# Two routings of the expert layer moved into the output stages of both mixers, with three smaller moves

## What was changed

In both output stages tile 1 is modulated, transposed and multiplied with the queries of heads 0 and 1 (class `Front`), and the first two groups are routed there; `peer` starts with their experts known. The prompt's tile is put last in layer 0, and its transposed tiles and output banks are doubled. In layer 1 tiles 3 and 4 get other banks for transposes and outputs, and the prompt scan's small inputs are loaded one stage earlier, in `project_second`. The V rows of one of the four deferred heads beside the projection (16 sums) go to the scan.

```diff
 def mixer_output(nc, m, a):
...
-            tile(0)
-            with pe.Fori(1, NT) as t:
-                tile(t)
+            turn(0)
+            output(0, 0)
+            turn(1)
+            output(0, 1)
+            output(1, 0)
+            turn(2)
+            output(1, 1)
+            front.transpose(pe)
+            output(2, 0)
+            front.queries(pe)
+            turn(3)
+            output(2, 1)
+            front.scores(pe)
+            output(3, 0)
+            turn(4)
+            output(3, 1)
+            output(4, 0)
+            output(4, 1)
...
             head_norm(0)
             head_norm(1)
-            dve.wait_ge(loaded, 16 * 4)
-            residual(0, 0)
-            with dve.Fori(2, NT) as t:
-                head_norm(t)
-                residual(t - 1, 1)
-            residual(NT - 1, 1)
+            residual(0)
+            dve.wait_ge(rest.sem, rest.at(0, "done"))
+            front.prepare(dve)
+            head_norm(2)
+            residual(1)
+            head_norm(3)
+            residual(2)
+            head_norm(4)
+            front.routes(dve, passed)
+            residual(3)
+            residual(4)
...
+class Front:
...
+    def queries(self, pe):
+        pe.wait_ge(self.copied, 1)
+        pe.wait_ge(self.keys_in, 48)
+        for R in range(2):
+            for p in range(2):
+                for k in range(KD):
+                    mm = pe.matmul(self.m.ps[:, self.bank + R, p * P:(p + 1) * P],
+                                   query_weights(self.m)[R][:, k, p * P:(p + 1) * P], self.xT[:, k, :],
+                                   start=k == 0, stop=k == KD - 1)
+            mm.then_inc(self.pe.sem, 1)
...
+    def routes(self, dve, passed):
+        for R in range(2):
+            for k in range(14):
+                routing_step(dve, self.m, self.b, self.layer, self.route, self.act_scores, self.act_exp, passed, R, R, k)
...
 def peer(nc, m, a, layer):
...
-            for n in range(3):
+            for n in range(T0, 3):
                 prepare(n)
-            for k in range(14):
-                route_piece(0, k)
+            if not fronted:
+                for k in range(14):
+                    route_piece(0, k)
             for r in range(TOPK):
                 dot(0, r)
-                if r < 14:
+                if r < 14 and not fronted:
                     route_piece(1, r)
...
 class Beside:
...
-        for r in range(TOPK + 4):
+        for r in range(TOPK):
+            if r < self.carried:
+                row_v(r)
+            row_u(r)
+        for r in range(TOPK, TOPK + 4):
             row_u(r)
         for i in range(self.count * TOPK):
-            row_v(i)
+            if i + self.carried < self.sums:
+                row_v(i + self.carried)
...
 def project_second(nc, m, a, tiles):
...
-    TANH_AFTER = [3, 8, 13, 18]
+    TANH_AFTER = [3, 8, 14, 21]
...
+            if not together:
+                w2, bg, nw = scan_in
+                for d in range(2):
+                    sp.dma_start(w2[d], a["gla_w_gate2"][d]).then_inc(scan_loaded, 16)
...
 def gla_scan(nc, m, a, rounds):
...
-                row_work(4 if is_first(i) else 3)
+                row_work(5 if is_first(i) else 4)
...
-                row_work(2)
+                row_work(3)
...
 def output_beside_prompt_scan(nc, m, a):
...
-            for k in range(2, N):
-                turn(k)
-                for n in range(2):
-                    output(k, n)
+            turn(2)
+            output(2, 0)
+            turn(3)
+            output(2, 1)
+            output(3, 0)
+            turn(4)
+            front.transpose(pe)
+            output(3, 1)
+            front.queries(pe)
+            output(4, 0, range(KD // 2))
+            front.scores(pe)
+            output(4, 0, range(KD // 2, KD))
+            output(4, 1)
...
-            for k in range(3, N):
-                head_norm(k)
-                residual(k - 1)
-            residual(N - 1)
+            head_norm(3)
+            head_norm(4)
+            residual(2)
+            front.prepare(dve)
+            residual(3)
+            front.routes(dve, passed)
+            residual(4)
```

More of the change, by code:

```diff
@@ L835, in layer_norm_sqrt, with mixer_output @@
     act.activation(m.stat[:, 14:15], m.stat[:, 14:15], ACT.Sqrt).then_inc(act_order.sem, 1)
-def mixer_output(nc, m, a, layer):
-    w = a[("mlstm_w_out", "gla_w_out")[layer]].rearrange("(k p) n -> p k n", p=P)
-    norm_w = a[("mlstm_norm_w", "gla_norm_w")[layer]]
+def mixer_output(nc, m, a):
+    layer, N = 0, NT
+    order = [1, 2, 3, 4, 0]
+    w, norm_w = a["mlstm_w_out"].rearrange("(k p) n -> p k n", p=P), a["mlstm_norm_w"]
     W = m.wrk[:, 0:KD * D].rearrange("p (k n) -> p k n", k=KD)
-    nw = m.qk[:, 0:D]
-    z = m.big[:, NT * NP_:NT * NP_ + D]
+    nw, z = row_of(m.big, 13), row_of(m.big, 15)
+    turned = [m.yT[:], row_of(m.big, 12).rearrange("p (k n) -> p k n", k=KD)]
+    out_bank = [2, 6]
     st6 = m.stat[:, 16:40]
-    mv = m.scr[:, 0:8].rearrange("p (h s) -> p h s", h=NH)
-    var = m.scr[:, 8:12]
+    mv = m.stat[:, 40:48].rearrange("p (h s) -> p h s", h=NH)
+    var = m.stat[:, 48:52]
+    n_norm = HV // norm_w.shape[0]
+    pair_at = lambda b: m.ps[:, b:b + 2, :].rearrange("p b n -> p (b n)")
     with Stage(nc, f"out{layer}") as st:
-        head = Order(st.sem("head"), "b0 b1 b2 b3 a0 a1 a2 a3 sq ms eps rstd n0 n1 n2 n3 weighed gated")
+        head = Order(st.sem("head"), "b0 b1 b2 b3 a0 a1 a2 a3 eps rstd n0 n1 n2 n3 weighed gated")
         rest = Order(st.sem("rest"), "scaled added " + NORM + " done")
@@ L855, in mixer_output @@
         loaded, transposed, copied, product = (st.sem(n) for n in ("loaded", "transposed", "copied", "product"))
-        passed, norm_loaded, next_in = (st.sem(n) for n in ("passed", "norm_loaded", "next_in"))
+        passed, norm_loaded = st.sem("passed"), st.sem("norm_loaded")
         w_loaded = [st.sem("w_loaded0"), st.sem("w_loaded1")]
+        front = Front(m, st, layer)
         block = st.block()
@@ L861, in _ @@
         def _(sp):
-            for h in range(HV // norm_w.shape[0]):
+            for h in range(n_norm):
                 s = norm_w.shape[0]
@@ L867, in _ @@
             sp.dma_start(W[:, :, HALF:D], w[:, :, HALF:D]).then_inc(w_loaded[1], 16)
[L869 to L875, removed]
@@ L876, in _ @@
-            sp.dma_start(sub_keys(m), a["subkeysT"][layer]).then_inc(next_in, 16)
-            sp.wait_ge(next_in, 112)
-        n_norm = HV // norm_w.shape[0]
+            front.load(sp, a)
+            front.loaded(sp)
         @block.tensor
         def _(pe):
[L883 to L889, removed]
-                tr.then_inc(transposed, 1)
-                if not first:
-                    pe.wait_ge(rest.sem, rest.at(t - 1, "scaled"))
-                pe.wait_ge(copied, t + 1)
-                for n in range(2):
[L895 to L901, removed]
-            tile(0)
-            with pe.Fori(1, NT) as t:
-                tile(t)
@@ new lines, in turn, with output @@
+            def turn(k):
+                pe.wait_ge(head.sem, head.at(k, "gated"))
+                if k > 0:
+                    pe.wait_ge(copied, k)
+                for c in range(KD):
+                    tr = pe.transpose(m.ps[:, c // 4, (c % 4) * P:(c % 4 + 1) * P], m.y[:, c * P:(c + 1) * P], m.ident)
+                tr.then_inc(transposed, 1)
+            def output(k, n):
+                if n == 0:
+                    pe.wait_ge(copied, k + 1)
+                    if k >= 2:
+                        pe.wait_ge(rest.sem, rest.at(k - 2, "scaled"))
+                if k == 0:
+                    pe.wait_ge(w_loaded[n], 16)
+                for c in range(KD):
+                    mm = pe.matmul(m.ps[:, out_bank[k % 2] + n, :], turned[k % 2][:, c, :], W[:, c, n * HALF:(n + 1) * HALF],
+                                   start=c == 0, stop=c == KD - 1)
+                if n == 1:
+                    mm.then_inc(product, 1)
@@ L911, in sqrt_head, with evacuate @@
                 act.activation(var, var, ACT.Sqrt).then_inc(head_act.sem, 1)
[L913 to L918, removed]
+            def evacuate(k):
+                act.wait_ge(transposed, k + 1)
+                if k >= 2:
+                    act.wait_ge(product, k - 1)
+                act.copy(turned[k % 2].rearrange("p k n -> p (k n)"), pair_at(0)).then_inc(copied, 1)
@@ L920, in _ @@
             sqrt_head(0)
             evacuate(0)
[L922 to L926, removed]
+            sqrt_head(1)
+            evacuate(1)
+            layer_norm_sqrt(act, m, rest, rest_act, 0)
+            sqrt_head(2)
+            evacuate(2)
+            front.copy_turned(act)
+            layer_norm_sqrt(act, m, rest, rest_act, 1)
@@ L928, in _, with head_norm @@
+            sqrt_head(3)
+            front.copy_queries(act)
+            evacuate(3)
+            layer_norm_sqrt(act, m, rest, rest_act, 2)
+            sqrt_head(4)
+            front.copy_scores(act, 0)
```

(252 more changed lines are left out.)

333 lines of the change are left out of this document (148 added, 185 removed).

## The computation

```python
D_MODEL, PEER_HEADS, PEER_NKEYS, PEER_KDIM, PEER_TOPK = 1024, 8, 128, 256, 16

def mixer_end(x, gate_row, hs, norm, o, w_out, g, b):          # as both mixers and the trunk do it
    y = (act(o) * norm(hs)) @ w_out
    return layer_norm(DEEPNORM_ALPHA * x + gate_row * y, g, b)

def peer_ffn(x, w_q, subkeys, u_tab, v_tab):                    # x is modulated: x * (1 + scale) + shift
    ...
        qh = _f32(xt @ w_q).reshape(PEER_TBLOCK, PEER_HEADS, 2, PEER_HALF)
        s = jnp.einsum('thpd,hpnd->thpn', qh, _f32(subkeys))
        v_top, i_top = lax.top_k(s, PEER_TOPK)
        cand = (v_top[:, :, 0, :, None] + v_top[:, :, 1, None, :]).reshape(...)
        sc, pos = lax.top_k(cand, PEER_TOPK)
        eidx = jnp.take_along_axis(cidx, pos, axis=-1).reshape(PEER_TBLOCK, PEER_HEADS * PEER_TOPK)
        gate = jax.nn.softmax(sc, axis=-1).reshape(PEER_TBLOCK, PEER_HEADS * PEER_TOPK)
        act = jax.nn.gelu(_f32(jnp.einsum('td,ted->te', xt, u_tab[eidx])))
        return jnp.einsum('te,ted->td', (gate * act).astype(xt.dtype), v_tab[eidx])
```

## The kernel as it stood

| what | value |
|---|---|
| time, median of 3 runs | 4434.9 us (4434.51 to 4436.19) |
| the profiled execution's time | 4431.07 us |
| its span | 4428.9 us |
| busy, TensorE / VectorE / ScalarE / GpSimd | 80% / 69% / 17% / 57% |
| mean granted TensorE clock | 0.933 of full speed |
| DMA busy, by 40 slices of 110.7 us | 6731239999999999999976534999999999999998 |
| one U row on VectorE (L1474) | 1219 ns, 1184 of them |
| one V row on TensorE (L1213) | two weight loads and four matmul records of 128x512 for 1024 columns |

### One profiled run, no edit

The page is one execution under the profiler, slowest core; times in us unless marked ns, Lnnn a source line. Parts: engine busy times, 40 slices in busy tenths (PEclk is TensorE's granted clock), DMA queues, the critical chain, the costliest instruction groups (busy, mean ns, idle before and its releaser), DMA issues. The chain is left out here.

```text
span 4428.9 us, 41652 instructions
## 1 busy us (share of the span) xinstructions
PE 3522.2 (80%) x11702; PEld 1754.0 (40%) x11702; DVE 3060.8 (69%) x7290; ACT 740.2 (17%) x2084; POOL 2518.7 (57%) x2589
## 2 busy tenths in 40 slices
PE   5987758888788888877956675887888888888876
PEld 3446534334344334422435343433333333333332
DVE  3754578767777777866778456766766767666776
ACT  0011111111111111111015131111111111111221
POOL 0000027767767777775754102776777777777775
PEclk8988879999999999999977877999999999999999
DMA  6731239999999999999976534999999999999998
GB/s 243 252 127 19 109 119 409 405 403 406 400 404 406 401 402 405 398 409 352 394 295 226 194 122 158 409 408 405 404 407 403 404 403 402 406 403 406 403 403 346
DMA packets 453088, 1491.63 MB, mean 337 GB/s; under 512 B 49860, under 2 KB 71236, under 8 KB 452612
## 3 DMA queue, kind: packets, MB, share of 16 engines
q0 software_dynamic: 368640, 1342.34, 77.1%
q1 hardware_dynamic: 80068, 138.34, 9.3%
q10 hardware_dynamic: 4160, 8.39, 0.6%
HBM read 1484.07 MB, written 4.82 MB: 336 GB/s over the span
## 5 line engine op out<-in xcount | busy, mean ns | idle before, releaser
L1474 DVE SCALAR_TENSOR_TENSOR wrk<-wrk,ps 128x1024 f32<-128x1024 f32 x1184 | 1441.7, 1219 | 792.7 <-DMA wrk<-in_peer_u,route_gate 791.9
L1332 POOL DMA_INDIRECT wrk<-in_peer_u,route_gate x1184 | 1129.1, 954 | 732.7 <-DVE route_gate L1467 359.0
L1213 PE MATMUL ps<-mod,diag 128*128 128x512 f32 x1152 | 566.4, 616 | 150.4 <-DMA mod<-in_peer_v,route_gate 150.0
L1341 POOL DMA_INDIRECT mod<-in_peer_v,route_gate x584 | 565.6, 968 | 178.9 <-issue 161.7
L1213 PE MATMUL ps<-mod,y 128*128 128x512 f32 x1184 | 528.1, 595 | 20.0 <-DMA mod<-in_peer_v,route_gate 19.8
L1213 PE MATMUL ps<-lnw,y 128*128 128x512 f32 x592 | 339.2, 727 | 222.6 <-ACT y L1279 222.3
L1213 PEld LDWEIGHTS ps<-mod,diag 128*128 128x128 f32 x1152 | 197.6, 189 | 512.0 <-DMA mod<-in_peer_v,route_gate 363.9
L1341 POOL DMA_INDIRECT lnw<-in_peer_v,route_gate x292 | 279.4, 957 | 206.4 <-DVE route_gate L1461 118.7
L1213 PE MATMUL ps<-big,diag 128*128 128x512 f32 x576 | 285.5, 618 | 100.9 <-DMA big<-in_peer_v,route_gate 100.9
L1213 PEld LDWEIGHTS ps<-mod,y 128*128 128x128 f32 x1184 | 217.1, 190 | 281.9 <-issue 217.7
L1341 POOL DMA_INDIRECT big<-in_peer_v,route_gate x292 | 275.8, 944 | 89.1 <-issue 71.7
(11 more groups left out here) (499 smaller groups left out, 4252.6 us busy)
## 6 DMA issues: line engine op xcount, KB each, us to landing
wrk<-in_gla_w_in SPq DMA_DIRECT2D x12, 2048.0 KB, 13.6
wrk<-in_peer_u,route_gate POOLq DMA_INDIRECT x1184, 9.4
big<-in_peer_w_q SPq DMA_DIRECT2D x16, 1024.0 KB, 16.6
mod<-modulation_rows SPq DMA_DIRECT2D x22, 512.0 KB, 6.8
lnw<-in_ada_w SPq DMA_DIRECT2D x14, 768.0 KB, 6.0
mod<-in_ada_w SPq DMA_DIRECT2D x40, 256.0 KB, 3.3
qk<-in_ada_w SPq DMA_DIRECT2D x13, 768.0 KB
mod<-in_ada_w SPq DMA_DIRECT2D x13, 768.0 KB, 6.0
```

The costliest lines, as they stand in the source:

```text
L1213: mm = pe.matmul(m.ps[:, b + h, :], diag[r], ring_v[r % RV][:, h * HALF:(h + 1) * HALF], start=r == 0 and i % 2 == 0, stop=r == on_pe(i) - ...
L1332: pool.indirect_dma_start(ring_u[r % RU], None, u, bass.IndirectOffsetOnAxis(ap=expert_slot(m, slot_at[work[i]])[:, r:r + 1], axis=0)).the ...
L1341: pool.indirect_dma_start(ring_v[r % RV], None, v, bass.IndirectOffsetOnAxis(ap=expert_slot(m, slot_at[work[i]])[:, r:r + 1], axis=0)).the ...
L1474: dve.scalar_tensor_tensor(out=ring_u[r % RU], in0=ring_u[r % RU], scalar=1.0, in1=xm_ps, op0=ALU.mult, op1=ALU.mult, accum_out=act_u[i % ...
```

## Measured

New time over old: 0.9949, so faster.

The kernel after takes 4411.1 us (median of 6 runs, 4408.3 to 4414.2) where the kernel before takes 4434.7 us; the ratio is 0.9949 with a 95% interval of 0.9937 to 0.9961, so it is about 23.6 us faster. Its profiled execution has a span of 4409.3 us.

The account below looks back on a forecast made before the run. The expert stages were taken as bound by DMA, so the start of the gathers counts there. Layer 0 +8, layer 1 -9 and the moved sums -9 gave -10, or 4425 us, 8 times in 10 between 4408 and 4441.

Parts of the forecast that it names:

- Sixteen sums less take about 23 us off: Layer 1's projection to scan: TensorE's wait for VectorE shrinks about 23 us, the scan pays perhaps 14, 9 us gained.
- the net is about 8 us lost: Layer 0's output stage and expert start: gathers start some 14 us later, second routing of about 9 us goes.
- 14 us of queries: Layer 0's output stage: TensorE puts some 14 us of queries ahead of tile 2's second half of 7.1 us.
- 9 us gained: Layer 1's output stage and expert start: gathers some 3 us sooner, first group quicker by 6.
- The way to end slower that the forecast named: Layer 0 gaps lower TensorE's clock (10 us), scan hides no moved sums (9 us): 4444 us; slower by over 0.2%: 0.12.

## Looking back

### Why the prediction was right in direction and too small

The forecast was 4425 us, 10 us less than before, as a sum of three terms: layer 0 +8, layer 1's output stage with the start of its experts -9, and the moved V sums (16 weighted sums of V rows on VectorE, taken from layer 1's projection to its scan) -9. The kernel takes 4411.1 us, 23.6 us less than before, and the traces before and after show the three terms as +4, -11 and -17. Each has the right sign; the third was mis-sized most.

**The main cause: 16 V sums were a tail of the projection.** Before, TensorE had finished the projection of layer 1 while VectorE, with the deferred experts beside it, still had V rows to sum; the stage ended 33 us behind TensorE. With only these sums moved to the scan the kernel took 4414.2 us against 4432.8, 18.6 us less. With twice as many moved the kernel after took 4433.4 us, as long as the kernel before beside it (4433.6): the projection could not get shorter than TensorE's own 176.6 us (it took 177.5), and the scan, 25.1 us longer, paid for all of the second batch.

**The mis-sized step:** "Sixteen sums less take about 23 us off; in the scan, itself led by VectorE, they cost perhaps 14." In the traces before and after they took 29.5 us off the projection and cost the scan 12.8. Over all five executions with 16 sums moved it was 23.0 to 29.5 off and 10.6 to 12.8 on, so 12 to 17 us in all where 9 were forecast. The cost was nearly right; the saving was forecast too small for all but one of the five. The 23 us are 1.4 us a sum. In the tail a sum took 1.86 us, though it runs only 1.28, because nothing else was left to fill VectorE's waits for the rows, and a wait at the end of a stage counts in full. The 29.7 us of the last 16 sums stand in the trace of the kernel before and could have been added up.

**Layer 0: "the net is about 8 us lost" was 4.2 in these two traces, and about 5 against the other executions with the old stage.** That it came so near is luck: two errors, of about 10 and 6 us, went opposite ways. The first is that the gathers began 4.2 us later and not 14. The order of the new waits was foreseen: 10 us of TensorE behind the head norm (10.32), 9 us of VectorE (9.98). But the "14 us of queries" were 7.31, so that the other wait of VectorE was 8.05 us and not 17. The prediction does not say where the 14 us are from; they are about twice the first group's 6.6 us in the kernel before, which ran at a granted clock of 0.56 soon after 11.5 us of idle, while the second group took 3.7 us. The stage grew by 27 us instead of 37. The second error is that the first group of experts, expected to be some 6 us quicker without the second routing, gave nothing: the expert stage kept its 1462.5 us. Row loads that now run beside its first gathers explain 2.0 us of that (without them the stage took 1460.5); the rest stays open. With the old output stage put back in layer 0 the rest of the change reached the first gather in 124.8 us instead of 130.2, and took 4403.8 us.

**Layer 1: "9 us gained" was 10.8, from other parts than forecast, so this near hit is luck too.** The first gather came 12.9 us sooner after the stage's start, not 3: the prompt scan's inputs, loaded one stage earlier, and the order of the first steps gave 7.0 us by themselves (forecast 3; the kernel with these alone took 4423.7 us against 4432.8), and the queries of the two heads took 7.31 us here too. The first group was forecast 6 us quicker, but from the first gather to the end it took 2.1 us longer, which is little more than executions of the same code differ. Without the row loads at the start of the expert stages that stretch fell by 5.5 us: as long as the experts were routed in the stage itself, these loads (issued at 604.1 us in layer 0, landed within 8 us) were over before the first gather at 628.0 us, and now the two share the DMA engines.

**The way to end slower that the forecast named** (the gaps in layer 0 lower TensorE's clock for 10 us more, and the scan hides none of the moved sums) did not come. TensorE's clock did fall in the gaps: behind 10.3 us of idle the transposes took 1.97 us at a granted clock of 0.50, where 1.04 to 1.09 are usual, and the next half output 8.13 us at 0.86 instead of 7.03 at 1.00. With the other gap, of 6.9 us, it is about 2 us each and not 10 in all. And the scan hid 6.5 of the 19.3 us of moved work.

The parts do not add up exactly: 18.6 us for the moved sums, 9 for the earlier inputs by the timed runs, 4 for the routing in layer 1 and 5 lost in layer 0 by the profiles make 26, where 23.6 were measured; the intervals of the timed parts are some 4 to 7 us to either side. The 4 us are the least certain of these: the kernel with all but layer 0's part was 29.0 us faster than the kernel before beside it, and less 18.6 and 9.0 that leaves 1.4 us for the routing in layer 1.

### What to carry to other kernels

When work of another engine runs beside a stage, see which engine ends the stage: what stands behind the last matmul costs its full time with all its waits, and moving just that much to a stage with gaps pays, while moving more only shifts the end. Routing or other preparation that is moved ahead of a stage needs a wait to fill: in layer 1 it fell into a wait that was there and by the traces gained about 4 us (no run put it in alone), in layer 0 its order made two new waits and it lost 5. Loads at the head of a stage are free only as long as the stage's own transfers start later; once these start at once, the two share the DMA engines. Issuing such loads in the stage before is the obvious next step, which was not tried here.

### What the runs showed of the hardware

In the kernel before, 32 query records of 128 columns took 6.60 us where only eight transposes lay between them and 11.5 us of idle, and 3.74 us a moment later. The busy times by window (window, length, busy us of TensorE and its weight loads, VectorE, ScalarE, GpSimd, granted clock, DMA share, GB/s):

```profile
609.70:616.40 6.70, 6.60 (x32) 6.41 (x32) 1.70 (x2) 0.01 (x1) 0.00 (x0) 0.56 0.33 135
617.30:621.20 3.90, 3.81 (x35) 3.62 (x33) 3.07 (x19) 1.34 (x3) 0.00 (x0) 1.00 0.02 4
```

In the kernel after come first the transposes behind 10.3 us of idle, then the half output after them, and last 64 query records in the middle of the outputs, which took 7.3 us at a granted clock of 1.00:

```profile
551.50:553.40 1.90, 1.85 (x9) 1.85 (x10) 0.00 (x0) 0.00 (x0) 0.00 (x0) 0.50 0.00 0
553.30:561.40 8.10, 8.10 (x20) 3.57 (x19) 0.00 (x0) 1.01 (x1) 0.00 (x0) 0.86 0.00 0
569.00:576.30 7.30, 7.30 (x66) 7.16 (x64) 6.65 (x17) 0.58 (x2) 0.00 (x0) 1.00 0.01 2
```

The granted clock stands for two levels, 1.2 GHz at 0.50 and 2.4 GHz at 1.00. The Trainium skill says in "TensorE: Matmul & The Clock Gate", part 1, that "the default state is throttled, and activity releases the throttle"; these rows agree (0.50 and 0.56 soon after idle time, 1.00 later).

The first gather of an expert stage (128 rows of 4 KB) was in use 4.8 us after its issue when it was alone, and 9.7 us (layer 0) or 10.9 us (layer 1) after it beside 2.1 MB of row loads that SyncE issues. Over all profiled executions it was 4.4 to 5.0 us in the eleven stages without such loads beside it and 9.6 to 10.9 in the five with them. Layer 1 of the kernel after:

```profile
2699.57 1.26 POOL L1567 DMA_INDIRECT wrk<-in_peer_u,route_gate  x1 [158.86 <-POOLq L123]
2710.46 1.22 DVE L1629 SCALAR_TENSOR_TENSOR wrk<-wrk,ps 128x1024 f32<-128x1024 f32 x1 [6.79 <-DMA wrk<-in_peer_u,route_gate]
```

The Trainium skill says in "DMA: Bandwidth & Descriptors", section "SWDGE vs HWDGE vs iDMA", that transfers issued by GpSimd and those issued by SyncE use different queues inside each DMA engine and that the engine takes turns between them; the doubled time of the first gather agrees with that, though no run here shows the turns themselves.
